# The last stage of a decoder layer inside the expert stage's engine programs

**Profiler page.** How to read it: one execution, slowest core, us unless ns; L and a number is a source line. 1 busy time by engine, 2 the same in 40 slices (tenths; PEclk the granted TensorE clock), 3 DMA queues, 4 the chain that set the end, 5 groups by cost and what they waited for, 6 DMA issues and landing times. The chain is left out here.

```text
span 1277.7 us, 18185 instructions
## 1 busy us (share of the span) xinstructions
PE 1186.6 (93%) x6596; PEld 901.1 (71%) x6596; DVE 903.8 (71%) x855; ACT 741.0 (58%) x761; POOL 303.2 (24%) x273
## 2 busy tenths in 40 slices
PE   3999999999999999899459999999999999999955
PEld 2777777777788887688347777777777777777732
DVE  3356666565475486444869989899898998989725
ACT  5365555555443436212347777877778777787613
POOL 1000000000211020100522454344543445433400
PEclk9999999999999998899779999999999999999978
DMA  5210101000310020833369999999999999999774
GB/s 181 67 34 17 34 18 33 18 18 1 72 42 26 1 100 33 299 99 125 108 246 402 398 390 383 377 382 385 389 383 377 381 383 390 383 387 385 279 297 182
DMA packets 83152, 271.63 MB, mean 213 GB/s; under 512 B 14640, under 2 KB 45472, under 8 KB 58528
## 3 DMA queue, kind: packets, MB, share of 16 engines
q1 hardware_dynamic: 72640, 248.31, 52.2%
q0 software_dynamic: 9312, 18.45, 4.4%
q10 hardware_dynamic: 1152, 4.19, 0.8%
HBM read 253.91 MB, written 25.79 MB: 219 GB/s over the span
## 5 line engine op out<-in xcount | busy, mean ns | idle before, releaser
L2144 PE MATMUL ps<-w_high,in_hi 128*96 128x512 f32 x512 | 204.1, 399 | 4.8 <-DVE hid L2072 2.9
L2144 PE MATMUL ps<-w_lower,in_hi 128*96 128x512 f32 x512 | 202.2, 395 | 0.0
L2144 PE MATMUL ps<-w_high,in_lo 128*96 128x512 f32 x512 | 202.2, 395 | 0.0
L1382 POOL DMA_INDIRECT x_g<-h_dram,who x33 | 155.7, 4719 | 40.3 <-POOL who L1378 27.7
L2086 DVE TENSOR_TENSOR d_lo<-cat,d_hi 128x2048 fp32r<-128x2048 f32 x64 | 146.3, 2287 | 24.6 <-ACT d_hi L2008 24.6
L2058 DVE TENSOR_TENSOR w_lower<-w_raw,w_high 128x2048 fp32r<-128x2048 f32 x62 | 141.7, 2286 | 24.2 <-ACT w_high L1987 24.2
L2063 DVE TENSOR_TENSOR w_lower<-w_raw,w_high 128x2048 fp32r<-128x2048 f32 x64 | 143.5, 2279 | 1.5 <-PEq L1464 1.5
L1993 ACT ACTIVATE w_high<-w_raw 128x2048 fp32r<-128x2048 f32 x62 | 118.9, 1919 | 27.6 <-PE ps L2144 15.5
L2008 ACT ACTIVATE d_hi<-cat 128x2048 fp32r<-128x2048 f32 x64 | 122.6, 1917 | 13.4 <-PEq L1464 10.5
L1987 ACT ACTIVATE w_high<-w_raw 128x2048 fp32r<-128x2048 f32 x62 | 118.4, 1909 | 0.0
L514 DVE TENSOR_TENSOR_SCAN prod<-cat 128x256 f32<-128x256 f32 (+7 forms) x64 | 83.4, 1344 | 41.7 <-ACT cat L442 41.6
(11 more groups left out here) (319 smaller groups left out, 2372.7 us busy)
## 6 DMA issues: line engine op xcount, KB each, us to landing
w_raw<-exp_w_gate SPq DMA_DIRECT2D x64, 1024.0 KB, 10.7
w_raw<-exp_w_up SPq DMA_DIRECT2D x64, 1024.0 KB, 12.2
cat<-exp_w_down SPq DMA_DIRECT2D x64, 1024.0 KB, 11.5
w_raw<-w_in SPq DMA_DIRECT2D x22, 512.0 KB, 3.9
xt<-x SPq DMA_DIRECT2D x8, 512.0 KB, 6.6
w_raw<-w_out SPq DMA_DIRECT2D x8, 512.0 KB, 5.1
x_g<-x SPq DMA_DIRECT2D x8, 512.0 KB, 3.9
x_dram<-cat SPq DMA_DIRECT2D x8, 512.0 KB, 5.0
```

The costliest lines, as they stand in the source:

```text
L1382: pool.indirect_dma_start(x_g[0:CAP, j, :], None, k["h2_dram"][:, :], bass.IndirectOffsetOnAxis(ap=who[j][0:CAP, 0:1], axis=0), bounds_che ...
L2144: mm = pe.matmul(out, x_[:, n // 3, :], w_[:, n // 3, :], start=(n == 0), stop=(n == 3 * KD - 1))
```

**Old kernel.**

- time, median of 3 runs: 1282.29 us (1279.93 to 1283.56)
- time of the profiled execution: 1279.33 us
- its span in the profile: 1277.7 us
- TensorE busy (matmul): 1186.6 us, 93%
- VectorE busy: 903.8 us, 71%
- ScalarE busy: 741.0 us, 58%
- GpSimd busy: 303.2 us, 24%

**Computes.**

```python
x = x + hybrid_mixer(h, ...)                 # x1 in the kernel
h = rmsnorm(x, ln2_g[l])
...
y = yb.reshape(n_slots, D) * slot_gate[:, None]
out = jnp.zeros((T + 1, D)).at[slot_tok].add(y)[:T]   # two rows per token
...
x = x + hierarchical_moe(h, ...)
return rmsnorm(x, ln_f_g)
```

**Modification.** The `combine` block is gone; its work stands at the end of the engine programs of `experts`, so each engine comes to it when its own work is done and waits for semaphores only. x1's eight tiles go to the place of down weights 0 (`cat[:, 0:4]`) and of gate weights (`pieces[:, 0:4]`), and each is read by a transfer of its own once that place is free; the first y2 half goes to the place of up weights and of down weights 1. VectorE adds `ya` to all eight x1 tiles; TensorE copies the sums of the odd tiles to PSUM and adds `yb` to them. VectorE does the even tiles' `yb` sums one ahead of the scaling. ScalarE calls a square root once ahead of the stage and uses `y[0]` for the squares that are not needed.

```diff
+        x1 = [cat[:, t] for t in range(4)] + [pieces[:, t] for t in range(4)]
+        ya = [pieces[:, t] for t in range(4, NT)] + [cat[:, t] for t in range(4, NT)]
...
-            landed = experts(k, c, tables, tiles, cat, in_parts, gf, gf_in, ya, yb)
-        with ExitStack() as c:
-            combine(k, c, cat, ya, yb, landed, gf, gf_in)
+            experts(k, c, tables, tiles, in_parts, gf, gf_in, x1, ya, yb)
...
 # SyncE, behind the loop
-            load_x1(0)
+            sp.wait_ge(dlo, 4 * n_less + 2)
+            for t in range(4):
+                fetch(x1, k["x1_dram"], t, x1_in)
             sp.wait_ge(glo, 4 * n_less + 4)
-            sp.sem_inc(sp_passed, 1)
+            for t in range(4, NT):
+                fetch(x1, k["x1_dram"], t, x1_in)
...
             sp.wait_ge(scattered[0], 16 * n_less + 32)
             sp.sem_inc(sp_passed, 1)
-            for t in range(NT):
-                sp.dma_start(ya[:, t], k["y2_dram"][t * P:(t + 1) * P, :]).then_inc(ya_in[t], 16)
-            load_x1(1)
+            for t in range(4):
+                fetch(ya, k["y2_dram"], t, ya_in)
+            sp.wait_ge(dlo, 4 * n_less + 4)
+            for t in range(4, NT):
+                fetch(ya, k["y2_dram"], t, ya_in)
...
 # ScalarE, behind the last eviction
+            act.activation(spare[:], ident[:, 0:1], ACT.Sqrt).then_inc(table, 1)
+            act.wait_ge(scattered[0], 16 * n_less + 32)
+            for t in range(NT):
+                wait_total(act, t)
+                if t >= 1:
+                    act.wait_ge(ssd, t)
+                act.activation(y[0][:], total(t), ACT.Square, accum_out=ss[:, t:t + 1]).then_inc(ssd, 1)
+                act.wait_ge(ssd, t + 1)
+                act.activation(rms[:, t:t + 1], ss[:, t:t + 1], ACT.Sqrt, bias=k["eps_t"][:], scale=1.0 / D).then_inc(rmsd, 1)
+                if t >= 2:
+                    store(t - 2)
...
 # VectorE, behind the last h_split
+            for t in range(NT):
+                dve.wait_ge(x1_in[t], 16)
+                dve.wait_ge(ya_in[t], 16)
+                dve.tensor_tensor(x1[t], x1[t], ya[t], ALU.add).then_inc(sum1, 1)
+            dve.wait_ge(gf_in, 16)
+            sums(0)
+            sums(2)
+            final(0)
+            final(1)
+            sums(4)
+            final(2)
+            final(3)
+            sums(6)
+            for t in range(4, NT):
+                final(t)
...
 # TensorE, behind the last down
             for t in range(1, NT, 2):
-                pe.wait_ge(x1_in[t // 4], 16)
-                pe.wait_ge(ya_in[t], 16)
+                if t == 3:
+                    pe.wait_ge(y_done, b + 4)
+                    pe.sem_inc(pe_passed, 1)
+                pe.wait_ge(sum1, t + 1)
                 for h in range(2):
-                    cols = slice(h * HALF, (h + 1) * HALF)
-                    pe.matmul(ps[:, t - 1 + h, :], ident[:], x1[:, t, cols], start=True, stop=False)
-                    pe.matmul(ps[:, t - 1 + h, :], ident[:], ya[:, t, cols], start=False, stop=False)
+                    pe.matmul(ps[:, t - 1 + h, :], ident[:], x1[t][:, h * HALF:(h + 1) * HALF], start=True, stop=False)
```

More of the change, by code:

```diff
@@ L182, in _build @@
         gf, gf_in = sb("gf", [P, D], F32, c0), sem("c_gf")
-        ya = pieces
         yb = high[:].rearrange("p a k n -> p (a k n)").rearrange("p (j n) -> p j n", n=T).bitcast(F32)
+        x1 = [cat[:, t] for t in range(4)] + [pieces[:, t] for t in range(4)]
+        ya = [pieces[:, t] for t in range(4, NT)] + [cat[:, t] for t in range(4, NT)]
         with ExitStack() as c:
@@ L1817, in mix_and_route, with experts @@
     return block_e, block_row, halves
-def experts(k, c, tables, tiles, cat, x_parts, gf, gf_in, ya, yb):
+def experts(k, c, tables, tiles, x_parts, gf, gf_in, x1, ya, yb):
     nc, sb, sem, ps, ident, G = (k[n] for n in ("nc", "sb", "sem", "ps", "ident", "G"))
@@ L1838, in experts, with on_pe, total, wait_total @@
     y = [sb(f"y{j}", [P, D], F32, c) for j in range(2)]
-    x1_in = [sem(f"c_x1_in{j}") for j in range(2)]
-    sp_passed = sem("e_sp_passed")
-    ya_in, yb_in = ([sem(f"c_{n}_in{t}") for t in range(NT)] for n in ("ya", "yb"))
+    sp_passed, pe_passed = sem("e_sp_passed"), sem("e_pe_passed")
+    x1_in, ya_in, yb_in = ([sem(f"c_{n}_in{t}") for t in range(NT)] for n in ("x1", "ya", "yb"))
+    ss, rms, inv = (sb(n, [P, NT], F32, c) for n in ("c_ss", "c_rms", "c_inv"))
+    spare = sb("c_spare", [P, 1], F32, c)
+    sum1, added, summed, ssd, rmsd, invd, od, stored, table = (
+        sem(f"c_{n}") for n in ("sum1", "added", "summed", "ss", "rms", "inv", "out", "stored", "table"))
+    def on_pe(t):
+        return t % 2 == 1
+    def total(t):
+        return ps[:, t - 1:t + 1, :].rearrange("p b n -> p (b n)") if on_pe(t) else x1[t]
+    def wait_total(eng, t):
+        if on_pe(t):
+            eng.wait_ge(summed, t // 2 + 1)
+        else:
+            eng.wait_ge(added, t // 2 + 1)
     where_made = sem("e_where")
@@ L1894, in _, with fetch @@
                          .rearrange("p o n -> p (o n)")).then_inc(gf_in, 16)
[L1896 to L1900, removed]
-            load_x1(0)
+            def fetch(to, from_, t, landed):
+                sp.dma_start(to[t], from_[t * P:(t + 1) * P, :]).then_inc(landed[t], 16)
+            sp.wait_ge(dlo, 4 * n_less + 2)
+            for t in range(4):
+                fetch(x1, k["x1_dram"], t, x1_in)
             sp.wait_ge(glo, 4 * n_less + 4)
-            sp.sem_inc(sp_passed, 1)
+            for t in range(4, NT):
+                fetch(x1, k["x1_dram"], t, x1_in)
             sp.wait_ge(ulo, 4 * n_less + 4)
@@ L1921, in _ @@
                 sp.dma_start(yb[:, t], k["y2_dram"][T + t * P:T + (t + 1) * P, :]).then_inc(yb_in[t], 16)
+            sp.wait_ge(stored, 16 * NT)
         @block.gpsimd
@@ L2019, in evict, with store @@
                                scale=weight[j][0:CAP, 0:1]).then_inc(y_done, 1)
+            def store(t):
+                act.wait_ge(od, t + 1)
+                act.dma_start(k["a"]["out"][0, t * P:(t + 1) * P, :], ya[t]).then_inc(stored, 16)
             d_split(0, 0, 16, 0, True)
@@ L2051, in _ @@
             evict(b + 1, 1, n_less)
+            act.activation(spare[:], ident[:, 0:1], ACT.Sqrt).then_inc(table, 1)
[9 more added lines that the diff above has]
+                    store(t - 2)
+            for t in range(NT - 2, NT):
+                store(t)
         @block.vector
@@ L2086, in d_split, with sums, final @@
                 dve.tensor_tensor(d_lo[:, part], w_d[j][:, part], d_hi[:, part].bitcast(F32), ALU.subtract).then_inc(dlo, 1)
+            def sums(t):
+                dve.wait_ge(sum1, t + 1)
+                dve.wait_ge(yb_in[t], 16)
+                dve.tensor_tensor(x1[t], x1[t], yb[:, t], ALU.add).then_inc(added, 1)
+            def final(t):
+                dve.wait_ge(rmsd, t + 1)
+                dve.reciprocal(inv[:, t:t + 1], rms[:, t:t + 1]).then_inc(invd, 1)
+                dve.wait_ge(invd, t + 1)
+                wait_total(dve, t)
+                dve.scalar_tensor_tensor(ya[t], total(t), inv[:, t:t + 1], gf[:], ALU.mult, ALU.mult).then_inc(od, 1)
             u_split(0, 0)
@@ L2252, in _ @@
                 for h in range(2):
-                    cols = slice(h * HALF, (h + 1) * HALF)
-                    mm = pe.matmul(ps[:, t - 1 + h, :], ident[:], yb[:, t, cols], start=False, stop=True)
+                    mm = pe.matmul(ps[:, t - 1 + h, :], ident[:], yb[:, t, h * HALF:(h + 1) * HALF], start=False, stop=True)
                 mm.then_inc(summed, 1)
[L2257 to L2299, removed]
 def kernel(**inputs):
```

**Outcome.** Change in run time: -1.5%.

The changed kernel takes 1262.6 us (median of 4 runs, 1262.07 to 1266.51) against 1282.65 us before (4 runs, 1279.93 to 1283.56): ratio 0.9851, 95% interval 0.9833 to 0.987, some 20 us less. The prediction was 1266 us, range 1261 to 1272 us.

The account below looks back on a forecast made before the run. The prediction held that the change acts only on the last 50 us, from last eviction and scatter through yb reads, sums and norm to stores. 1282.3 - 14.5 - 2 = 1266 us, range 1261 to 1272 us.

Parts of the forecast that it names:

- the stretch between the issue of the second-half reads and VectorE's end: Last stage, yb issue to VectorE's end: 22 us in place of 36.5, a gain of 14.5 us.
- the first landing: First yb data arriving in the last stage, claimed some 2.5 us after its issue.
- waits in VectorE's chain: VectorE's work behind the first yb landing: 3 us of waiting for ScalarE and TensorE.
- the 16.5 us that the forecast counted: VectorE behind the first yb landing: 4 sums of 1.2 us and 8 times 1.28 + 0.16 us.
- the late x1 reads: The 2 MB of x1 issued at 1222.16 us move early, so the last scatter meets emptier queues: 2 us.
- the tail of stores: Stores behind VectorE's end, 3.9 us, claimed to stay.
- The way to the other side: VectorE's first sums hold GpSimd's scatter or yb reads arrive late, stores collide: some 1287 us; slower given 0.01.
- The three terms: Last stage: 14.5 us from yb issue to VectorE's end, 2 us at the last scatter, store tail unchanged.

**Why the prediction was right.**

The main cause of the 20 us: the first additions (x1 plus the first half of y2) stood behind a barrier that opened at 1241.8 us, after the reads of the second half had been issued, though their data had landed before (the first half of y2 by about 1231.9 us, the last of x1 at about 1237.9 us), and the change lets them run in the wait for the last scatter. With that wait put back alone, and VectorE still doing the additions, the kernel took 1272.0 us in place of 1262.6 us: 9.4 of the 20 us. With the odd tiles' first additions moved back to TensorE as well it took 1276.8 us: 14.2 of 20. Some 2 us of the barrier's price was TensorE's clock: after 13.4 us without work it was granted 0.52 of full speed, and its 16 first matmuls took 15.8 us, against 13.7 us for the same 16 where nothing held them.

- The forecast took 14.5 us from the stretch between the issue of the second-half reads and VectorE's end (36.5 us to 22 us). The traces show 36.5 us to 20.8 us, so 15.7 us. The forecast counted 2.5 us to the first landing and 3 us of waits in VectorE's chain; the first sum of the second half came 3.3 us after the issue, and from there VectorE ended 17.5 us later. Of these it worked 15.8 us, for the 16.5 us that the forecast counted, and waited once, 1.63 us, for the transfer of its second tile, and not for ScalarE or TensorE as forecast. So the total came near by errors that partly cancel: the landing 0.8 us too early, the work 0.7 us and the waits 1.4 us too long.
- The forecast put the late x1 reads at 2 us, because the last scatter would meet emptier queues. From the scatter's start to the issue of the reads that wait for it, 6.9 us fell to 4.3 us, so 2.5 us. With these 2 MB read late again, and nothing else undone, that stretch was 7.4 us and the kernel took 1265.9 us.
- The forecast let the tail of stores stay at 3.9 us; it was 3.2 us. No run shows why.
- The forecast gave the 14.5 us to two things without dividing them: TensorE's 16 additions held the second-half matmuls, and they began only after the barrier. Both are right for the kernel before, but the barrier is the larger: with these additions on TensorE and no barrier the kernel took 1263.8 us, 1.2 us more than the changed kernel and within the uncertainty; behind the barrier's wait the same move cost 4.8 us. The additions were dear mainly because they began 4.5 us after the issue of the second-half reads, and less because TensorE did them.
- The way to the other side that the forecast named, VectorE's first sums holding GpSimd's scatter, was present in a small form: GpSimd's part of the last scatter took 1.55 us beside these sums, against 0.91 us before. It cost at most 0.9 us: from the scatter's start to the issue that waits for it lay 4.3 us, and 3.5 us where the wait kept VectorE still.

The three terms measured in the traces are 2.5 + 15.7 + 0.7 = 18.9 us; the medians differ by 20 us, and the forecast of 16.5 us was short of both by a small amount in each term, all in the same direction. The measured 1262.6 us lies 1.6 us inside the fast end of the range.

**What to carry to other kernels.**

A program block's barrier can cost more than its own length, as here: work whose inputs were ready stood behind the slowest engine's last act, the issue of transfers that this work does not read. Look in the view of a tile for landed data that nobody waits for: its readers were held by something else, perhaps by work that could have been done earlier. And before moving work off an engine because that engine is busy last, see whether it would fit into an idle stretch of the same engine: here the place in time was worth 9.4 us, the choice of engine about 1 us with the early start and 4.8 us without it.

**What the runs showed of the hardware.**

GpSimd's indirect scatter took 1.55 us in the changed kernel, where VectorE ran additions of two SBUF tiles without a break and had begun the one at 1231.74 us before the scatter started at 1232.20 us. It took 0.92 us with the additions held by the wait, and also 0.92 us in the kernel where VectorE did only the even tiles, though there an addition began at 1231.30 us, just after the scatter's start at 1231.14 us. The Trainium skill, in "SBUF — State Buffer", section "Who interferes with whom", says that a VectorE instruction with two SBUF inputs contends with a GpSimd instruction that reads SBUF, and that issue order decides who blocks. The scatter's instruction takes its list of rows from an SBUF tile (`where`), so the three lengths agree with that; no run here isolates it.

The last scatter's completion is seen later when more reads lie on SyncE's queue: from its start to the issue that waits for it lay 6.9 us (the kernel before) and 7.4 us (the kernel with x1's second half read late) where SyncE had issued 6 MB since the scatter before, and 3.5, 3.8, 4.1 and 4.3 us in the four kernels where it had issued 4 MB. The Trainium skill, in "DMA: Bandwidth & Descriptors", section "Queues, rings and completion order", says that each of the 16 transfer engines takes turns by packet between the queues that have work for it. That agrees in direction; the page gives no size for this case.

TensorE's granted clock was 1.00 (2.4 GHz) throughout the windows from 1216 to 1252 us in the changed kernel's trace. In the kernel before it was 0.58 from 1222 to 1226 us, within the last down products, which took 7.3 us there against 5.8 us after the change. The idle gaps ahead of these products are the same in both traces, so what made the clock fall is open, and the change gets no credit for it. In the kernel before it was also 0.52 from 1241 to 1246 us, behind 13.4 us without a matmul; the changed kernel's longest stretch without one, up to its last matmul, was 2.24 us, and its clock stayed at 1.00.
